# Mixer woven by tiles of 512 tokens: projection, attention and recurrence together

### What is the reference?

```python
h = modulate(rmsnorm(x, norm1_g), sh1, sc1)
xr, gr, q, k, v = split(h @ w_in)            # 1024 -> 5 x 512
y_rnn = rg_lru(conv4(xr)) * gelu(gr)         # gates r, i: block-diagonal matmuls, sigmoid
# a = exp(c * r * log_sigmoid(lam)); h_t = a_t h_{t-1} + sqrt(1 - a^2) * (i * xc)
y_att = softmax(q k^T / 8 + bias) v          # 8 heads of 64, chunks of 64 frames, 8 chunks back
x = x + g1 * (concat(y_rnn, y_att) @ w_out)  # 1024 -> 1024
h = modulate(rmsnorm(x, norm2_g), sh2, sc2)
ug, uv = split(conv3(h @ w_up))              # 1024 -> 2 x 2816
x = x + g2 * ((silu(ug) * uv) @ w_down)
out = rmsnorm(x, final_g)
# sh1, sc1, g1, sh2, sc2, g2 = split(silu(c) @ ada_w + ada_b)
```

### Which lines change?

A tile of 512 tokens becomes the unit of the mixer. One static list, `SEQ`, gives the order of all work up to the second norm, and every engine walks the same list. Tile 0 is projected alone. Then, for s = 1, 2, 3, the projection and recurrence of tile s are woven with the attention of tile s-1; the attention of tile 3 is woven with the output projection of tiles 0 to 2. Attention takes two key steps together: four score matmuls, then four bias matmuls, and the values of the pair before. Scores use banks 0 to 3, outputs and denominators banks 4 and 5 (one of each), and all else shares banks 6 and 7 in turn. q is kept for two tiles, k and v for three. The input weights (5 buffers) stay resident. VectorE now evicts nearly all of xr, q, k and v, and does the second norm's multiplication; GpSimd does the squares of the norms from tile 1 on. The recurrence works on 512 tokens, its last state being carried in a small parameter. Squares of the second norm go to `h2`.

```diff
+def tile_items(s):
+    def inp(p, mc):
+        return ("I", p, mc, s)
+    out = [("yr", s - 1, f) for f in range(4)] if s else []
+    out += [("xc", s)]
+    mods = {0: [], 1: [4, 5, 6], 2: [7, 8, 9], 3: [10, 11]}[s]
+    if s == 1:
+        out += [("M", 4), ("M", 5)]
+    out += [inp(XR, 0), inp(XR, 1), ("cv", s, 0), inp(XR, 2), ("cv", s, 1), inp(XR, 3), ("cv", s, 2)]
+    if s in (1, 2):
+        out += [("sq", s + 1, kc) for kc in range(8)]
+    if s == 2:
+        out += [("M", 7)]
+    out += [inp(K, 0), ("cv", s, 3), inp(K, 1), inp(K, 2), ("R", s, 0, 0), ("R", s, 0, 1), ("ga", s, 0), inp(K, 3)]
+    if s >= 2:
+        out += [("M", mods[-2])]
+    out += [("R", s, 1, 0), ("R", s, 1, 1), ("ga", s, 1), inp(Q, 0), ("R", s, 2, 0), ("R", s, 2, 1), ("ga", s, 2), inp(Q, 1),
+            ("R", s, 3, 0), ("R", s, 3, 1), ("ga", s, 3), inp(Q, 2), inp(Q, 3), ("sr", s)]
+    if s == 0:
+        out += [("sq", 1, kc) for kc in range(8)]
+    if s in (1, 2):
+        out += [("N", s + 1)]
+    if s:
+        out += [("M", mods[-1])]
+    nxt = [("h", s + 1, kc) for kc in range(8)] if s in (1, 2) else []
+    for mc in range(4):
+        out += [("sc", s, mc), inp(V, mc)] + nxt[2 * mc:2 * mc + 2]
+    out += [inp(GATE, mc) for mc in range(4)]
+    if s == 0:
+        out += [("N", 1)] + [("h", 1, kc) for kc in range(8)]
+    return out
...
+WEIGHT = {"I": 8, "O": 8, "N": 8, "S": 8, "M": 11, "R": 1}
+def weave(batches, items):
+    share = [3 if ATT[2 * b + 1]["last"] else 2 for b in batches]
+    total = sum(WEIGHT.get(i[0], 0) for i in items)
+    out, done, at, cum = [], 0, 0, 0
+    for n, b in enumerate(batches):
+        out.append(("A", b))
+        if n:
+            out.append(("P", b - 1))
+        if n == len(batches) - 1:
+            out.append(("P", b))
+        cum += share[n]
+        while at < len(items) and (done < total * cum / sum(share) or not WEIGHT.get(items[at][0], 0)):
+            done += WEIGHT.get(items[at][0], 0)
+            out.append(items[at])
+            at += 1
+    return out + items[at:]
...
+    for s in (1, 2, 3):
+        out += weave(BATCHES[s - 1], tile_items(s))
+    items, late = out_items()
+    out += weave(BATCHES[3], items) + [("u",)]
...
+def by_act(e):
+    return e[0] in ("R", "N", "S") or (e[0] == "I" and (e[1] == GATE or (e[3] == 0 and e[1] != XR and e[2] % 2 == 1)))
...
+        def free(e):
+            n = ENT[e]
+            if n >= 2:
+                emptied(h, RING[n - 2])
...
+        def scores(b):
...
+            for k in (2 * b, 2 * b + 1):
...
+                if k >= 2:
+                    h.wait_ge(ex, k - 1)
+                for e in range(2):
...
+                    h.matmul(bank(sb + e, nco), kr[(g["gkb"] // 4) % 3][pr, c, kb * 128:(kb + 1) * 128],
+                             qr[g["qt"] % 2][pr, c, g["tlo"] * 64:g["tlo"] * 64 + nco], start=True, stop=False)
+            for k in (2 * b, 2 * b + 1):
...
+                for e in range(2):
+                    ins = h.matmul(bank(sb + e, nco), ident_bf[:], Etab[:, 2 * c + e, g["d0"]:g["d0"] + nco], start=False, stop=True)
+                ins.then_inc(qk_mm, 1)
...
+            elif what == "P" and ATT[2 * e[1] + 1]["last"]:
...
+                if u >= 1:
                     h.wait_ge(ya, u)
-                h.reciprocal(rden[:], bank(db)).then_inc(rd, 1)
+                h.reciprocal(rden[:], bank(5)).then_inc(rd, 1)
                 h.wait_ge(rd, u + 1)
-                h.tensor_tensor(hy[:, 4 + c, qt * 512:(qt + 1) * 512], bank(ob), rden[:], ALU.mult).then_inc(ya, 1)
+                h.tensor_tensor(ya_all[:, c, tile(qt)], bank(4), rden[:], ALU.mult).then_inc(ya, 1)
```

```diff
-        for kc in range(8):
-            h.dma_start(out=xfull[:, kc, :], in_=xT[kc * 128:(kc + 1) * 128, :]).then_inc(x_in[kc], 16)
...
+        for t in (1, 2, 3):
+            h.wait_ge(h1, 8 * t)
+            load_x(t)
...
+        for i in (2, 3, 0, 1):
+            h.dma_start(out=ada0[i][:], in_=ada_v[:, :, i * 512:(i + 1) * 512]).then_inc(a0_in[i], 16)
+        h.dma_start(out=winb[XR][:], in_=win_v[:, :, 0:512]).then_inc(win_in[XR], 16)
```

More of the change, by code:

```diff
@@ L20 @@
 SB_END = 229344
-LAG = 3
 TR = {0: (0, 1), 1: (0, 3), 2: (0, 5), 3: (0, 7), 4: (0, 7), 5: (2, 7), 6: (4, 7), 7: (6, 7)}
[L26 to L59, removed]
+XR, GATE, Q, K, V = range(5)
 def att_steps():
     out = []
-    for c in range(4):
-        for qt in range(4):
+    for qt in range(4):
+        for c in range(4):
             js = [4] + [j for j in (0, 1, 2, 3, 5, 6, 7) if 4 * qt - 4 + j >= 0]
@@ L73 @@
 N_ATT = len(ATT)
-XB = (1, 2, 0, 1)
+BATCHES = [[b for b in range(N_ATT // 2) if ATT[2 * b]["qt"] == qt] for qt in range(4)]
+def tile_items(s):
[29 more added lines that the diff above has]
+    return out
@@ new lines, in out_items @@
+def out_items():
+    out, late = [("yr", 3, f) for f in range(4)], []
+    for t in range(3):
+        for m in range(8):
+            out.append(("O", t, m))
+            if late:
+                out.append(late.pop(0))
+            if t and m == 2:
+                out.append(("S", t - 1))
+                late = [("n2", t - 1, j) for j in range(8)]
+    return out, late
+WEIGHT = {"I": 8, "O": 8, "N": 8, "S": 8, "M": 11, "R": 1}
[15 more added lines that the diff above has]
+    return out + items[at:]
@@ new lines, in sequence @@
+def sequence():
+    out = [("sq", 0, kc) for kc in range(8)] + [("N", 0), ("M", 2), ("M", 3)]
+    out += [("hs", 0, kc) for kc in range(8)] + [("M", 0), ("M", 1)] + [("ha", 0, kc) for kc in range(8)]
+    out += tile_items(0) + [("et",)]
+    for s in (1, 2, 3):
+        out += weave(BATCHES[s - 1], tile_items(s))
+    items, late = out_items()
+    out += weave(BATCHES[3], items) + [("u",)]
+    for m in range(8):
+        out.append(("O", 3, m))
+        if late:
+            out.append(late.pop(0))
+        if m == 2:
+            out.append(("S", 2))
+            late += [("n2", 2, j) for j in range(8)]
+    return out + late
@@ L77, in build_program @@
+SEQ = sequence()
+RING = [i for i in SEQ if i[0] in WEIGHT] + [("S", 3)]
+ENT = {e: n for n, e in enumerate(RING)}
+def by_act(e):
+    return e[0] in ("R", "N", "S") or (e[0] == "I" and (e[1] == GATE or (e[3] == 0 and e[1] != XR and e[2] % 2 == 1)))
+BYA = [by_act(e) for e in RING]
+CNT = [sum(1 for m in range(n + 1) if BYA[m] == BYA[n]) for n in range(len(RING))]
 def build_program():
@@ L154, in build_program @@
[L154 to L162, removed]
@@ L174, in build_program @@
-    ntmp = [alloc("ntmp%d" % i, [128, 512], F32, at=STAGE0 + 65600 + 8192 + 2048 * i) for i in range(4)]
+    pbuf = [alloc("pbuf%d" % i, [128, 2, 512], BF16) for i in range(4)]
+    rden = alloc("rden", [128, 512], F32)
+    qr = [alloc("qr%d" % i, [128, 4, 512], BF16) for i in range(2)]
+    kr = [alloc("kr%d" % i, [128, 4, 512], BF16) for i in range(3)]
+    vr = [alloc("vr%d" % i, [128, 4, 512], BF16) for i in range(3)]
+    winb = [alloc("winb%d" % i, [128, 8, 512], BF16) for i in range(5)]
@@ new lines, in build_program @@
+    G0 = off[0]
+    yr_all = alloc("yr_all", [128, 4, 2048], BF16)
+    ya_all = alloc("ya_all", [128, 4, 2048], BF16)
+    ada0 = [alloc("ada0_%d" % i, [128, 8, 512], BF16, at=G0 + 8192 * i) for i in range(4)]
+    X0 = off[0]
+    xt = alloc("xt", [128, 8, 512], F32)
+    wout = [alloc("wout%d" % i, [128, 8, 512], BF16, at=X0 + 8192 * i) for i in range(2)]
+    H0 = off[0]
+    hb = [alloc("hb%d" % i, [128, 8, 512], BF16) for i in range(2)]
+    xr = alloc("xr", [128, 4, 520], BF16)
+    t_A = [alloc("t_A%d" % i, [128, 512], F32) for i in range(4)]
@@ new lines, in build_program @@
+    t_B = [alloc("t_B%d" % i, [128, 512], F32) for i in range(4)]
+    t_C = [alloc("t_C%d" % i, [128, 512], F32) for i in range(4)]
+    t_xcb = [alloc("t_xcb%d" % i, [128, 512], BF16) for i in range(4)]
+    rstd = alloc("rstd", [128, 512], F32)
+    ada1 = alloc("ada1", [128, 8, 512], BF16)
+    x2t = [alloc("x2t%d" % i, [128, 8, 512], F32, at=H0 + 16384 * i) for i in range(3)]
+    NT0 = H0 + 49152
+    ntmp = [alloc("ntmp%d" % i, [128, 512], F32, at=NT0 + 2048 * i) for i in range(4)]
+    rstd2 = [alloc("rstd2_%d" % i, [128, 512], F32, at=NT0 + 8192 + 2048 * i) for i in range(2)]
@@ L181, in build_program @@
[L181 to L185, removed]
+    WD1 = CA0 + 24576
+    H2 = WD1 + 3 * 5632
+    h2 = alloc("h2", [128, 8, 2048], BF16, at=H2)
+    gbuf = alloc("gbuf", [128, NFC, 2048], BF16, at=H2 + 32768)
@@ L186, in build_program @@
+    WD2 = H2 + 32768 + 90112
+    assert G0 - 40960 <= H2 and H2 + 32768 <= G0 and WD2 + 5 * 5632 <= SB_END, (G0, H2, WD2)
+    wdt = [alloc("wdt%d" % m, [128, NFC, 128], BF16, at=WD1 + 5632 * m if m < 3 else WD2 + 5632 * (m - 3)) for m in range(8)]
+    x2f = [alloc("x2f%d" % i, [128, 8, 512], F32, at=H2 + 16384 * i) for i in range(2)]
     sq3 = [alloc("sq3_%d" % i, [128, 512], BF16, at=LOW0 + 1024 * i) for i in range(2)]
@@ L201, in sem @@
         return stack.enter_context(nc.semaphore("s_" + name))
```

(200 more changed lines are left out.)

630 lines of the change are left out of this document (199 added, 431 removed).

### What does the profiler show before the change?

One profiled execution on the slowest core, in us unless ns is written; L12 is line 12 of the kernel. 1 busy time (PEld: TensorE's weight loads), 2 busy tenths in 40 slices (PEclk: granted clock), 3 DMA queues, 4 the chain that ended last, 5 costly groups with the idle time before them and its releaser, 6 DMA issues.

```text
span 977.8 us, 12370 instructions; the slowest of 8 cores (962.0 to 977.8 us)
## 1 busy us (share of the span) xinstructions
PE 851.9 (87%) x4416; PEld 363.8 (37%) x4416; DVE 476.9 (49%) x424; ACT 434.9 (44%) x507; POOL 222.4 (23%) x153
## 2 busy tenths in 40 slices
PE   0528986875979999979979999999999999999994
PEld 0113432332432333334434444444444444444441
DVE  0045113656556445443357777777777772131333
ACT  1465344443466565635775444445544441122121
POOL 1000011322312000003564433443344331011011
PEclk9978997997777888999999999999999999999997
DMA  9992339874604100064983662112221106041522
GB/s 159 297 163 42 44 38 161 115 87 51 79 1 129 45 2 1 2 110 149 250 183 53 102 101 45 30 36 44 44 38 29 21 1 172 1 122 52 172 87 86
DMA packets 46923, 81.72 MB, mean 84 GB/s; under 512 B 4752, under 2 KB 25616, under 8 KB 45840
## 3 DMA queue, kind: packets, MB, share of 16 engines
q0 software_dynamic: 25552, 38.83, 27.7%
q1 hardware_dynamic: 21312, 42.10, 14.7%
HBM read 102.97 MB, written 16.78 MB: 122 GB/s over the span
## 4 chain that ended last, share of the span: by engine, by line
PE 80%; DMA 7%; DVE 5%; ACT 4%; issue 2%; POOL 1%; SPq 1%; DVEq 0%; ACTq 0%; POOLq 0%
PE psum L547 30%; PE psum L588 16%; PE psum L441 10%; PE psum L540 5%; PE psum L489 5%; PE psum L444 3%; PE psum L487 3%; PE psum L503 3%; DMA wring<-ada_w 3%; DMA xfull<-xT 2%; ACT hy L635 2%; DVE t_acc L857 2%; PE psum L507 2%; DMA aring<-ada_w 2%; POOL ntmp L374 1%
## 5 line engine op out<-in xcount | busy, mean ns | idle before, releaser
L547 PE MATMUL psum<-h,uring 128*128 128x512 bf16 x1408 | 306.3, 380 | 7.2 <-ACT h L722 4.3
L547 PEld LDWEIGHTS psum<-h,uring 128*128 128x128 bf16 x1408 | 137.9, 98 | 175.2 <-issue 10.7
L752 ACT ACTIVATE ca<-psum,prm 128x1024 f32<-128x1024 f32 x88 | 106.0, 1204 | 150.5 <-PE psum L547 143.8
L588 PE MATMUL psum<-gbuf,wdt 128*128 128x512 bf16 x704 | 156.7, 379 | 0.0
L387 POOL TENSOR_TENSOR gbuf<-ca,ca 128x1024 bf16<-128x1024 f32 x44 | 103.6, 2355 | 190.8 <-DVE ca L920 190.8
L918 DVE SCALAR_TENSOR_TENSOR ca<-psum,prm,ca 128x1023 f32<-128x1023 f32 x88 | 112.9, 1283 | 68.8 <-ACT ca L752 68.8
L441 PE MATMUL psum<-hy,wring 128*128 128x512 bf16 x512 | 124.9, 408 | 16.7 <-ACT hy L635 11.8
L920 DVE SCALAR_TENSOR_TENSOR ca<-psum,prm,ca 128x1022 f32<-128x1022 f32 x88 | 112.9, 1283 | 9.2
L696 ACT ACTIVATE pbuf<-psum 128x1024 bf16<-128x1024 f32 (+1 forms) x112 | 77.4, 704 | 50.5 <-PE psum L489 48.8
L588 PEld LDWEIGHTS psum<-gbuf,wdt 128*128 128x128 bf16 x704 | 68.9, 98 | 82.9
L441 PEld LDWEIGHTS psum<-hy,wring 128*128 128x128 bf16 x512 | 52.6, 104 | 86.2 <-issue 35.5
(11 more groups left out here) (99 smaller groups left out, 742.6 us busy)
## 6 DMA issues: line engine op xcount, KB each, us to landing
uring<-wup POOLq DMA_DIRECT2D x22, 512.0 KB, 6.4
xfull<-xT SPq DMA_DIRECT2D x8, 1024.0 KB, 25.6
aring<-ada_w POOLq DMA_DIRECT2D x8, 1024.0 KB, 11.9
x2t<-xT SPq DMA_DIRECT2D x32, 256.0 KB, 7.5
x2d<-x2t SPq DMA_DIRECT2D x32, 256.0 KB, 10.3
x2f<-x2d SPq DMA_DIRECT2D x32, 256.0 KB, 7.0
outT<-x2f SPq DMA_DIRECT2D x32, 256.0 KB, 3.7
wdt<-wdn POOLq DMA_DIRECT2D x8, 704.0 KB, 11.3
```

The source lines that it names most:

```text
L547: ins = h.matmul(bank(4 * part + t), uring[f % NU][:, kc, part * 128:(part + 1) * 128], h2[:, kc, t * 512:(t + 1) * 512], start=kc == 0, s ...
L588: ins = h.matmul(bank(dg % 6), wdt[m][:, kc, :], gbuf[:, kc, t * 512:(t + 1) * 512], start=kc == 0, stop=kc == NFC - 1)
L752: h.activation(ca[:], banks2(b0), AF.Identity, bias=p_fcb[:, cidx:cidx + 1], scale=p_fcw[:, cidx * 3 + 2:cidx * 3 + 3]).then_inc(ci, 1)
```

### How long did it take before?

| quantity | value |
|---|---|
| time, median of 3 | 979.97 us (970.02 to 980.0) |
| profiled execution | 979.32 us |
| its span, slowest core | 977.8 us |
| TensorE matmul busy | 851.9 us (87%) |
| VectorE busy | 476.9 us (49%) |
| ScalarE busy | 434.9 us (44%) |
| GpSimd busy | 222.4 us (23%) |
| share of TensorE in the chain that ended last | 80% |

### What was predicted before the run?

TensorE was to bound the woven mixer: 52 + 170 + 122 + 57 = 401 us, plus a tail of 15 and 55 for stalls and clock, so the feed-forward starts at about 471 instead of 513; 938 us, range 908 to 968.

### Did it help?

New time over old: 1.030, so slower.

The changed kernel took 1007.05 us (median of 4; the undisturbed runs 1004.87 to 1007.56) against 979.99 us before: a ratio of 1.03, 95% interval 1.0195 to 1.0405. Measured again beside the experiments it took 1007.21 us against 973.79 us, ratio 1.0338 (1.0302 to 1.0374). So it is slower by 27 to 33 us, where 42 us less were forecast. The ratios leave out the few executions in which one half of the chip ran at a lower clock.

The account below looks back on a forecast made before the run.

Parts of the forecast that it names:

- The start: Before the projection: with one 512-token tile loaded and normalized first, it begins at 52 us, not 85; about 33 us less.
- TensorE's work: In the woven mixer: 170 us for projection with recurrence, gates and modulation, 122 for attention near full clock, 57 for output projection.
- 55 us for stalls and clock: Woven mixer: two PSUM banks for evictions, VectorE blocked 3.36 us per reciprocal, in-order queues and clock losses cost 55 us.
- The tail: After the output projection, 484 to 513 us: shrinks from 29 us to about 15, the last tile's norm still exposed.
- The strongest way to the other side: Woven part: evictions wait behind recurrence, reciprocals, table loads; clock 0.75; 450 us instead of 404, about 984 total; slower 0.06.

### Why was the prediction wrong?

**The main cause.** Weaving bound TensorE's static order to queues in which long steps stand ahead of short evictions, with too few PSUM banks to ride over them. In the mixer TensorE waits 112.6 us where it waited 55, against 21 us won at the start. 51 us of it are waits for one of the two result banks to be emptied (6 before), 20 are for exponentials (2 before), 12 for the attention product on VectorE (5 before), and 25 stand at the passage from tile 0 to tile 1.

What each is worth was measured by single edits. The dearest single item is the 16 reciprocals of 3.36 us on VectorE: with plain copies in their place the changed kernel took 976.2 us instead of 1007.2, 29 us less by the ratios, while the same edit in the kernel before gave only 5 us. 24 us are thus a cost that the new order made of an old instruction. A third bank for results (with the denominators folded into the outputs' bank) gave 24 us, a second accumulator in the same way 15 us, and moving one modulation piece and one norm at the passage gave 18 us. Copies, third result bank and moved pieces together gave 67 us and 938.6 us. The waits for exponentials did not shrink in any of these by more than 3 us, and what stands ahead of the exponentials was not isolated.

**The start: the new time right, the old one misread.** The projection was to begin at 52 us instead of 85, 33 us earlier. It began at 53.75. But the kernel before begins at 74.8 us and not at 85, so 21 us were won. The sum of the forecast does not use the 85, so this is no part of its error.

**TensorE's work: 26 us too low.** 170 us of projection, gates and modulation, 122 of attention and 57 of output projection, 349 in all, were costed near full clock. The changed kernel shows 375 us at a mean clock of 0.89. For the attention the forecast put a clock near full in place of the 0.84 in its row, and gave no reason. That 0.84 was the slowest core's; in the same execution cores 0, 1, 4 and 7 show 0.95 to 0.96 in that stretch, so little was to be won on them. And the new order did not fill TensorE's gaps, it made more of them. With copies, third bank and moved pieces, where 53 us of the waiting are gone, the clock is 0.93 and the busy time 359 us. The passage at 113 to 144 us shows best how the two go together: TensorE busy 6.4 of 31 us, granted clock 0.54.

**The term that failed: 55 us for stalls and clock.** The mixer took 488 us; less the 349 of work and the 15 forecast for the tail (the stretch between output projection and steady feed-forward), 124 us remain where 55 stood: the 26 us of busy time above 349, and 98 us of waiting. The 69 us of difference are the whole error (1007 - 938). The causes were named, two result banks, evictions on VectorE, reciprocals of 3.36 us, in-order queues, but they were put in as one allowance and never counted. A count was at hand: 16 reciprocals of 3.36 us with a product of 0.69 are 65 us in which no eviction by VectorE can pass, and two result groups of 1.73 us fill both banks in 3.5 us of it.

**What was not seen at all.** Modulation pieces 4 and 5 stand side by side with one buffer between them, so TensorE waits 12.5 us for a load that starts only when piece 4 is done. And the norm of tile 1, with 16 memsets of the mask behind it (3 us), stands alone at the end of tile 0, 12.2 us. Both can be read from the changed kernel. The second is less than it looks: moved into tile 0, the norm made TensorE wait 8.4 us for GpSimd's squares and 7 us for evictions behind it, and the first scores came no earlier. Nor was it foreseen that TensorE would wait 20 us for exponentials, which cost it 2 us when attention ran alone.

**The tail.** It was to shrink from 29 us to 15. The 29 were counted from 484 us, where the output projection still runs: its last matmul in the kernel before ends at about 491 us and the feed-forward runs steadily from 513, 22 us. In the changed kernel the same is 522 to 541.8, 20 us. So the tail shrank by 2 us and not by 14.

**The strongest way to the other side** that the forecast named had the right mechanism, evictions behind recurrence steps and reciprocals, with 984 us and a chance of 0.06 for slower. It asked for a clock of 0.75 throughout, which did not come (0.89). The waits alone were enough. With VectorE, ScalarE and GpSimd each under 60% busy in the stretch (VectorE 257 of 488 us) the load looks harmless; what counts is how long one instruction holds a queue at the moment another engine needs it.

### What carries over to other kernels?

Before work of several stages is woven into one static order, list the instructions longer than the time in which TensorE fills its free PSUM banks, and ask of each who stands behind it: a long step in a separate stage is hidden, the same step among evictions is paid each time. An instruction's cost is a property of the order, so cost it again after reordering. Place any item that waits for a single-buffered load far behind the item that frees the buffer. Moving short evictions to a second loaded in-order queue may lose time: 18 of 0.69 us moved from VectorE to ScalarE cost 8 us. And before the granted clock of the slowest core is taken for the kernel's own, look at the other cores.

### What did the hardware show that was not expected?

The gains of separate edits nearly added up (71 us alone, 67 together), although all of them shorten waits of one engine. Part of each gain is busy time: between the changed kernel and the one with copies for the reciprocals TensorE's busy time for the same matmuls fell from 375.4 to 365.0 us on the slowest cores and from 371 to 365 on the middle ones, with the clock at 0.92 instead of 0.89 to 0.90.

In the profiled execution of the kernel before, cores 2 and 3 ran from 290 to 427 us at a clock of 0.83 and 0.84, cores 0, 1, 4 and 7 at 0.95 to 0.96. They reached the steady feed-forward at 512 and 513 us, cores 1, 4, 5 and 7 at 502 to 505. What sets the two apart was not isolated.

ScalarE's table loads more than doubled, since exponentials now alternate with the gate's gelu and the recurrence's square root: 14 in the kernel before, 31 in the changed one. The two largest groups of them (busy us, mean ns, idle before):

```profile
L745 ACT ACT_TABLE_LOAD x10 | 12.8, 1283 | 0.9 <-PE psum L517 0.7
L709 ACT ACT_TABLE_LOAD x9 | 11.5, 1283 | 22.5 <-PE psum L492 22.4
```

The Trainium skill, page "ScalarE: Activation LUTs", section "What ACT_TABLE_LOAD costs", gives about 1283 ns for such a load, as this trace does. 17 more loads are 22 us of ScalarE's time; what they cost the kernel was not measured by itself.
